# A causal convolution fed from PSUM, its history recomputed by the input matmul, in a hybrid decoder step on 8 cores

## The chip, the cores and the metric

The kernel runs on all 8 cores of one Trainium2 chip. Each core takes one of the 8 prompt sequences (2048 tokens) and 16 of the 128 sample sequences (8 tokens each), with its own copy of every weight; the cores exchange nothing. The metric is the device time of the slowest core, in microseconds (us). Five engines work side by side on a core and meet at semaphores: TensorE (PE), VectorE (DVE), ScalarE (ACT), GpSimd (POOL) and SyncE (SP). Each runs its own queue strictly in the order written.

## The reference, cut to what matters

One decoder layer with a mixer (RG-LRU and causal pooling) and a gated ConvFFN. The part around the change:

```python
h = rmsnorm(x, norm1_g)
z = jnp.einsum('bsd,de->bse', h, w_in)          # 1024 -> 1536
zx, zg, zp = z[..., :512], z[..., 512:1024], z[..., 1024:]
xc, new_lru_buf = causal_dwconv(zx, lru_buf, lru_conv_w, lru_conv_b)   # 4 taps, per channel
hl, h_last = rg_lru(xc, h0, lru_wa, lru_ba, lru_wx, lru_bx, lru_lambda)
lru_out = hl * jax.nn.gelu(zg)
pool_out, new_pool_buf = pool_mixer(zp, pool_buf, pool_w, pool_scale, start)
x = x + jnp.einsum('bse,ed->bsd', jnp.concatenate([lru_out, pool_out], -1), w_out)
# then rmsnorm, ffn_up (1024 -> 6144), 3-tap conv, gelu gate, ffn_down, final rmsnorm
```

The convolution is `y[t] = b + sum_j w[j] * zx[t + j - 3]`, j = 0..3. Before position 0 a prompt sees zeros. The last 3 rows of `zx` are an output.

## The kernel before

The tokens go through in three groups (`GROUPS`, L24): 768, 768 and 512 prompt tokens, the last one with the 128 sample tokens. Each group runs its mixer, the output projection (`wout_A`, `wout_B`), the FFN up part (`up_pair`) and the FFN down part (`down_final`), and its first norm is made during the FFN down part of the group before. A weight arena is shared by mixer and FFN, so the weights are loaded again for each group: `w_in` during the down part, `w_out` at the start of the mixer, `ffn_up` after the mixer (L834 makes POOL wait until all other queues have come to the mixer's end before it issues the first of these loads).

A group's mixer works through segments of columns (tokens lie along the free dimension, channels on partitions): two segments of 384 in groups 0 and 1, two of 256 and one of 128 sample tokens in group 2. A segment has four stages, closures of `mixer_segment`:

- `fronta`: 64 matmuls of `w_in` (`w_in_mm`, L453) give the four channel blocks of `zx` (c = 0..3), then the four of `zp` (g = 0..3), each block into one of the 8 PSUM banks. DVE copies a `zx` block into the SBUF tile `ext` (L479) behind 3 columns of history that POOL put there (L477); POOL saves the last 3 columns for the next segment (L481). ACT copies a `zp` block to SBUF (L495), with POOL copies of its history around it (L493, L496).
- `frontb`: 32 matmuls give the four blocks of `zg`; ACT makes the gelu of each into `gz[c]` (L595).
- `mid`: `stageC` makes the convolution on DVE, for c = 0, 1 and then for c = 2, 3: one TENSOR_SCALAR (tap 3 and bias, L505) and three SCALAR_TENSOR_TENSOR (L512) per block, all from `ext`. Then PE makes the pooling, g = 0..3, with 2, 4, 8 and 16 shifted matmuls and one more (L617, L619) per block, and ACT evicts each (L625). In the very first segment DVE adds a correction to each (L606, L610, L621).
- `back`: DVE casts the convolved blocks to bf16 (L525), PE makes the two gates (L528, L531), ACT their tanh (L538, L540), exp (L544) and sqrt (L553), DVE the scan (L559 to L586), POOL the product with `gz[c]` (L588).

The order is written out by hand (L812 to L823): for segment A and then B it is fronta(A), frontb(A), mid(A), the rest of the deferred first norms (`norm1_tail`, PE transposes L417 among them), fronta(B), back(A), frontb(B), mid(B), and so on, back(last). `gz[c]` has one buffer, so the gelu of the next segment waits until POOL has used the last one (L588).

Banks are handed out in turn when the program is built (`newbank`, L223). A bank is tracked with `excl=True`: whoever writes it waits for all its readers, and a reader waits for the readers before it. All ACT instructions of this kind are issued by one helper and carry its line, L320, in the profile; so do the DMAs with L910.

Of the kernel before, what the change touches and what calls it, by code (L numbers as in the profile page):

```python
# [118 lines left out]
def build_program():  # L119
# [40 lines left out]
    with es:  # L160
# [39 lines left out]
        stats_t = sb("stats", [128, 192])  # L200
        histx_t = sb("histx", [128, 4, 3])
# [20 lines left out]

        def newbank():  # L223
            b = banks[bank_rr[0] % 8]
            bank_rr[0] += 1
            return b
# [44 lines left out]
        h1T_a = cm.bf16([128, 8, GMAX])  # L271
        h1Tb = [T(h1T_a[:, :, i * 128:(i + 1) * 128]) for i in range(6)]
# [169 lines left out]
        def mixer_segment(gi, col0, L, S, Ls, tiles, kind, first_seq, last_prompt):  # L442
# [10 lines left out]
            def w_in_mm(m):  # L453
                bk = newbank()

                def mm(e, m=m, bk=bk):
                    ins = None
                    for kc in range(8):
                        ins = e.matmul(bk.ap[:, 0:L], lhsT=w_in_bf[:, kc, m * 128:(m + 1) * 128],  # L459
                                       rhs=h1T_a[:, kc, col0:col0 + L], start=(kc == 0), stop=(kc == 7))  # L460
                    return ins
                P.op("pe", mm, reads=h1 + [w_in_T[m // 6]], writes=[bk])
# [548 lines left out]
```

How the kernel before makes its waits and increments, by code:

```python
            def play(eng, q):  # L902
                own = sems[q.sem_key]
                for item in q.ops:
                    if item[0] == "wait":
                        eng.wait_ge(sems[item[1]], item[2])
                    elif item[0] == "op":
                        item[1](eng).then_inc(own, 1)
                    else:
                        eng.dma_start(out=item[1], in_=item[2]).then_inc(sems[item[3]], 16)
```

## Time and profile before

| | us |
|---|---|
| median of 2 runs (1194.39 to 1196.09) | 1195.24 |
| the profiled execution | 1196.07 |
| its span on the slowest core (core 7) | 1194.5 |
| spans of the 8 cores | 1169.3 to 1194.5 |
| busy PE / DVE / ACT / POOL on core 7 | 834.7 / 670.2 / 514.3 / 175.1 |
| mean granted PE clock on core 7 | 0.883 of full |

The profiled execution's time is 1.6 us above its span (launch and end). An engine's busy time is a sum over the whole span; the stages have different limits, so the rows below are read by stretch: in a timeline row stand the start, the time, the engine, the line, the operation with output and input, the count, and in brackets how long the engine sat idle before it and who released it.

### The profile page before, as it was taken

To read this page: it belongs to the slowest core of one execution; us is meant where nothing else is said; L and a number is where in the kernel's file an instruction comes from. 1 tells how busy PE (TensorE), PEld (TensorE's weight loads), DVE (VectorE), ACT (ScalarE), POOL (GpSimd) and SP (SyncE) were. 2 spreads that over 40 slices of the span, in tenths; PEclk is the share of its full clock that TensorE was granted. 3 is DMA by queue.
4 is the path that set the end of the run, shared out by engine and by line. 5 is a ranking of instruction groups with operands and counts; after the bars stand their busy time and mean duration, and the time that the engine had idled before them with its cause. 6 is when DMAs were issued, how large, how long until landed. Compare 5 with 4: busy or idle time off the path is not lost.

```text
span 1194.5 us, 17952 instructions; the slowest of 8 cores (1169.3 to 1194.5 us)
## 1 busy us (share of the span) xinstructions
PE 834.7 (70%) x5018; PEld 487.5 (41%) x5018; DVE 670.2 (56%) x1549; ACT 514.3 (43%) x1063; POOL 175.1 (15%) x299
## 2 busy tenths in 40 slices
PE   1285468988889767368988889795345665665595
PEld 1143135544434334134544444384124544454342
DVE  4045646988722224656887742236654777777622
ACT  5026445655515455444655534556323334334210
POOL 2212211112100012211121200032110111120000
PEclk9998678999989889678999999998667889989798
DMA  6750174888873420073898883240045656754002
GB/s 180 117 85 0 10 85 68 128 119 113 134 142 106 122 38 1 0 89 53 106 122 126 117 145 109 97 80 2 0 56 84 91 79 89 100 75 85 2 36 103
DMA packets 103425, 98.39 MB, mean 82 GB/s; under 512 B 4896, under 2 KB 85280, under 8 KB 103328
## 3 DMA queue, kind: packets, MB, share of 16 engines
q0 software_dynamic: 95984, 72.66, 43.5%
q1 hardware_dynamic: 7344, 24.59, 6.2%
q8 instruction: 43, 0.70, 0.2%
q14 instruction: 54, 0.44, 0.1%
HBM read 159.47 MB, written 10.41 MB: 142 GB/s over the span
## 4 chain that ended last, share of the span: by engine, by line
PE 34%; DMA 26%; DVE 14%; issue 12%; ACT 9%; POOL 3%; DVEq 1%; ACTq 0%; SPq 0%; POOLq 0%
DMA sb_arena<-ffn_up 22%; PE ps L762 15%; PE ps L675 10%; ACT sb_arena L320 7%; PE ps L459 6%; DVE sb_arena L696 3%; DVE sb_arena L582 2%; DMA sb_arena<-w_in 2%; POOL sb_arena L910 2%; DMA sb_wa_bd<-wa 2%; DVE sb_arena L741 1%; DVE sb_arena L572 1%; PE ps L617 1%; DVE sb_arena L706 1%; ACT L320 1%
## 5 line engine op out<-in xcount | busy, mean ns | idle before, releaser
L675 PE MATMUL ps<-sb_h2T,sb_arena 128*128 128x386 bf16 (+2 forms) x2304 | 381.1, 327 | 119.1 <-DVE sb_arena L696 52.1
L675 PEld LDWEIGHTS ps<-sb_h2T,sb_arena 128*128 128x128 bf16 x2304 | 231.7, 103 | 263.4 <-issue 151.9
L696 DVE SCALAR_TENSOR_TENSOR sb_arena<-ps,sb_vecs,sb_arena 128x384 f32<-128x384 f32 (+3 forms) x576 | 293.5, 564 | 78.9 <-ACT sb_arena L320 78.5
L320 ACT ACTIVATE sb_arena<-ps,sb_vecs 128x384 f32<-128x384 f32 (+4 forms) x404 | 224.1, 569 | 169.7 <-PE ps L675 150.0
L762 PE MATMUL ps<-sb_arena 128*128 128x512 bf16 x816 | 183.9, 388 | 17.2 <-DVE sb_arena L732 8.7
L320 ACT ACTIVATE sb_arena<-sb_X 128x1024 f32<-128x1024 f32 (+1 forms) x51 | 53.7, 1054 | 217.1 <-DVE sb_X L767 123.5
L459 PE MATMUL ps<-sb_arena 128*128 128x384 bf16 (+2 forms) x672 | 103.8, 322 | 53.0 <-ACT sb_arena L320 26.7
L910 POOL DMA_DIRECT2D sb_arena<-ffn_up x72 | 64.1, 891 | 450.2 <-DMA sb_arena<-ffn_up 302.0
L762 PEld LDWEIGHTS ps<-sb_arena 128*128 128x128 bf16 x816 | 81.2, 100 | 117.1 <-issue 26.4
L320 ACT ACTIVATE sb_arena<-ps 128x128 f32<-128x128 f32 (+5 forms) x106 | 41.8, 401 | 171.9 <-DVE sb_arena L732 57.4
L459 PEld LDWEIGHTS ps<-sb_arena 128*128 128x128 bf16 x672 | 67.4, 107 | 88.2 <-issue 63.2
L320 ACT ACTIVATE sb_arena<-sb_arena 128x384 f32<-128x384 f32 (+2 forms) x196 | 86.8, 453 | 2.7 <-DVE sb_arena L696 2.4
L433 PE MATMUL ps<-sb_ident,sb_arena 128*128 128x128 bf16 x184 | 18.8, 264 | 95.8 <-DVE sb_arena L396 95.8
L706 DVE TENSOR_TENSOR sb_arena<-sb_arena 128x384 bf16<-128x384 f32 (+1 forms) x144 | 72.6, 505 | 19.0 <-ACT sb_arena L320 18.9
L767 DVE TENSOR_TENSOR sb_X<-ps,sb_X 128x512 f32<-128x512 f32 x34 | 23.5, 691 | 95.0 <-PE ps L762 95.0
L643 PE MATMUL ps<-sb_arena 128*128 128x512 bf16 x272 | 71.5, 425 | 0.1
L433 PEld LDWEIGHTS ps<-sb_ident,sb_arena 128*128 128x128 bf16 x184 | 14.6, 118 | 103.2 <-issue 102.5
L479 DVE COPY sb_arena<-ps 128x384 f32<-128x384 f32 (+1 forms) x24 | 12.3, 514 | 57.1 <-PE ps L459 52.7
L643 PEld LDWEIGHTS ps<-sb_arena 128*128 128x128 bf16 x272 | 28.9, 108 | 37.6 <-issue 14.7
L528 PE MATMUL ps<-sb_arena,sb_wa_bd 128*128 128x384 bf16 (+2 forms) x28 | 9.8, 354 | 48.2 <-DVE sb_arena L525 47.5
L320 ACT ACT_TABLE_LOAD x30 | 38.5, 1283 | 11.0 <-POOL sb_arena L588 6.9
L741 DVE SCALAR_TENSOR_TENSOR sb_arena<-sb_arena,sb_vecs 128x128 f32<-128x128 f32 x96 | 33.7, 351 | 10.3 <-DVE sb_arena L737 0.5
(88 smaller groups left out, 645.2 us busy)
## 6 DMA issues: line engine op xcount, KB each, us to landing
sb_arena<-ffn_up POOLq DMA_DIRECT2D x72, 512.0 KB, 7.6
sb_arena<-ffn_down POOLq DMA_DIRECT2D x36, 512.0 KB, 9.6
sb_arena<-w_in POOLq DMA_DIRECT2D x6, 1536.0 KB, 16.7
y<-sb_arena SPq DMA_DIRECT2D x17, 512.0 KB, 2.8
sb_X<-xp SPq DMA_DIRECT2D x16, 512.0 KB, 5.9
sb_arena<-w_out POOLq DMA_DIRECT2D x3, 2048.0 KB, 15.5
sb_grep<-g2r SPq DMA_DIRECT2D x3, 512.0 KB, 4.4
sb_grep<-gfr SPq DMA_DIRECT2D x3, 512.0 KB, 3.3
```

Source lines behind the costliest of these rows:

```text
L320: return lambda e: e.activation(out=out, in_=in_, func=func, **kw)
L433: ins = e.transpose(out=bkb[:, kc * 128:(kc + 1) * 128], in_=xn.ap[:, kc * 128:(kc + 1) * 128], identity=ident_t[:, :])
L459: ins = e.matmul(bk.ap[:, 0:L], lhsT=w_in_bf[:, kc, m * 128:(m + 1) * 128], rhs=h1T_a[:, kc, col0:col0 + L], start=(kc == 0), stop=(kc == 7))
L582: P.op("dve", lambda e, st=st, hb=hb, init=init: e.tensor_tensor_scan(out=hb.ap[:, 0:L], data0=st["a"].ap[:, 0:L], data1=st["ti"].ap[:, 0: ...
L643: ins = e.matmul(bk.ap[:, :], lhsT=mixedT_a[:, kc, t * 128:(t + 1) * 128], rhs=w_out_bf[:, kc, half * 512:(half + 1) * 512], start=(kc == ...
L675: ins = e.matmul(bk.ap[:, 0:N], lhsT=upb[stg][:, gv, kc, j * 128:(j + 1) * 128], rhs=h2T_t[:, kc, 2 + c0 - hist: 2 + c0 + L], start=(kc == ...
L696: P.op("dve", lambda e, o_=o_, i_=i_, tap=tap, ch=ch: e.scalar_tensor_tensor(out=o_, in0=i_, scalar=vcol(V_FCW, tap * 48 + ch), in1=o_, op ...
L706: P.op("dve", lambda e: e.tensor_tensor(out=actT_a[:, pr, c0:c0 + L], in0=gb.ap[:, 0:L], in1=acc[:, 1, 0:L], op=ALU.mult), reads=[gb, aT[1 ...
L741: P.op("dve", lambda e, gv=gv, ch=ch, a3=a3, tap=tap, sh=sh: e.scalar_tensor_tensor(out=a3, in0=ue.ap[:, gv, :, 2 - sh:2 - sh + LS], scala ...
L762: ins = e.matmul(bk.ap[:, :], lhsT=actT_a[:, c, t * 128:(t + 1) * 128], rhs=wd_bf[:, c, half * 512:(half + 1) * 512], start=(c == 0), stop ...
L767: P.op("dve", lambda e, bk=bk, xs_=xs_: e.tensor_tensor(out=xs_, in0=bk.ap[:, :], in1=xs_, op=ALU.add), reads=[bk, X[t]], writes=[X[t]])
L910: eng.dma_start(out=item[1], in_=item[2]).then_inc(sems[item[3]], 16)
```

## The change

In prompt segments the copy to `ext` and the POOL history copies are gone. The matmul for a `zx` block takes 3 more columns on the left (`hist`), so that the 3 history columns of `zx` are computed again from the normed input `h1T`, which gets 3 columns in front; in the first segment of all there is no history (H = 0). Between groups POOL saves the last 3 columns of `h1T` (`h1hist`) and puts them back in front at the start of the next group, behind the issue of the `w_out` load in POOL's queue. `stageC` reads the bank itself: ACT makes tap 3 and bias, DVE the other three taps. A `zx` bank is held (`held_banks`) from `fronta` until `stageC` is recorded, and `newbank` passes it over. The sample segment stays as it was.

```diff
         def newbank():
-            b = banks[bank_rr[0] % 8]
-            bank_rr[0] += 1
-            return b
+            while True:
+                i = bank_rr[0] % 8
+                bank_rr[0] += 1
+                if i not in held_banks:
+                    return banks[i]
...
-            def w_in_mm(m):
+            H = 0 if (is_s or first_seq) else HX
+            def w_in_mm(m, hist=0):
...
-                        ins = e.matmul(bk.ap[:, 0:L], lhsT=w_in_bf[:, kc, m * 128:(m + 1) * 128],
-                                       rhs=h1T_a[:, kc, col0:col0 + L], start=(kc == 0), stop=(kc == 7))
+                        ins = e.matmul(bk.ap[:, 0:L + hist], lhsT=w_in_bf[:, kc, m * 128:(m + 1) * 128],
+                                       rhs=h1T_a[:, kc, HX + col0 - hist: HX + col0 + L], start=(kc == 0), stop=(kc == 7))
...
-                  bk = w_in_mm(c)
+                  bk = w_in_mm(c, hist=H)
...
-                      P.op("pool", lambda e, st=st, c=c: e.tensor_copy(out=st["ext"].ap[:, 0, 0:3], in_=histx_t[:, c, :]),
-                           reads=[histx[c]], writes=[st["ext"]])
-                      P.op("dve", lambda e, st=st, bk=bk: e.tensor_copy(out=st["ext"].ap[:, :, 3:3 + L], in_=as3(bk.ap[:, 0:L])),
-                         reads=[bk], writes=[st["ext"]])
-                      P.op("pool", lambda e, st=st, c=c: e.tensor_copy(out=histx_t[:, c, :], in_=st["ext"].ap[:, 0, L:L + 3]),
-                           reads=[st["ext"]], writes=[histx[c]])
+                      zxbank[c] = bk
+                      held_banks.add(banks.index(bk))
...
             def stageC(cs):
+                if not is_s:
+                    for c in cs:
...
+                        P.op("act", act_fn(st["acc"].ap[:, 0:L], bk.ap[:, H:H + L], AF.Identity, scale=vcol(V_CW, 3 * 4 + c),
+                                           bias=vcol(V_CB, c)), reads=[bk, vecs], writes=[st["acc"]])
+                    for j in (2, 1, 0):
+                        sh = 3 - j
+                        for c in cs:
...
+                            P.op("dve", lambda e, o_=o_, i_=i_, j=j, c=c: e.scalar_tensor_tensor(
+                                out=o_, in0=i_, scalar=vcol(V_CW, j * 4 + c), in1=o_, op0=ALU.mult, op1=ALU.add),
+                                reads=[bk, vecs], writes=[st["acc"]])
+                    for c in cs:
+                        held_banks.discard(banks.index(zxbank[c]))
+                    return
...
             P.dma("pool", "d_w", w_out_bf[:, :, :], w_out_v[:, :, :], writes=[w_out_T])
+            if gi > 0:
+                P.op("pool", lambda e: e.tensor_copy(out=h1T_a[:, :, 0:HX], in_=h1hist_t[:, :, 0:HX]),
+                     reads=[h1hist], writes=[h1T_hist])
```

**TensorE, first segment of group 1, from the last block of zg to the second pooling block.** ps0 to ps7 are the banks; the words in brackets name the engines' semaphores that the instruction waits for. Before, the zx blocks lay in ps4 to ps7:

```order
L459 MATMUL ps7<-sb_arena 128x384 [waits s_dve]
L459 MATMUL ps7<-sb_arena 128x384 x7
L617 MATMUL ps0<-sb_arena,sb_pws 128x384 [waits s_act]
L617 MATMUL ps0<-sb_arena,sb_pws 128x384
L619 MATMUL ps0<-sb_arena,sb_pwn 128x384
L617 MATMUL ps1<-sb_arena,sb_pws 128x384 [waits s_act]
```

Now, with the zx blocks in the same four banks:

```order
L469 MATMUL ps3<-sb_arena 128x384 [waits s_act]
L469 MATMUL ps3<-sb_arena 128x384 x7
L645 MATMUL ps4<-sb_arena,sb_pws 128x384 [waits s_dve,s_act]
L645 MATMUL ps4<-sb_arena,sb_pws 128x384
L647 MATMUL ps4<-sb_arena,sb_pwn 128x384
L645 MATMUL ps5<-sb_arena,sb_pws 128x384 [waits s_dve,s_act]
```

The zg blocks have moved from the zx banks to the zp banks (ps0 to ps3), and the pooling blocks from the zp banks to the zx banks, where each waits for the readers of a zx block: the tap on ACT and the three taps on DVE.

**ScalarE, second segment of group 1, from the last gelus to the first tanh.** Before:

```order
L320 ACTIVATE sb_arena<-ps2 128x384
L320 ACTIVATE sb_arena<-ps3 128x384
L320 ACTIVATE sb_arena<-ps4,sb_vecs 128x384
L320 ACTIVATE sb_arena<-ps5,sb_vecs 128x384
L320 ACTIVATE sb_arena<-ps6,sb_vecs 128x384
L320 ACTIVATE sb_arena<-ps7,sb_vecs 128x384
L320 ACTIVATE sb_arena<-ps0,sb_der 128x384
```

Now:

```order
L328 ACTIVATE sb_arena<-ps2 128x384
L328 ACTIVATE sb_arena<-ps3 128x384
L328 ACTIVATE sb_arena<-ps4,sb_vecs 128x384
L328 ACTIVATE sb_arena<-ps5,sb_vecs 128x384
L328 ACTIVATE sb_arena<-ps6,sb_vecs 128x384
L328 ACTIVATE sb_arena<-ps7,sb_vecs 128x384
L328 ACTIVATE sb_arena<-ps4,sb_vecs 128x384
L328 ACTIVATE sb_arena<-ps5,sb_vecs 128x384
L328 ACTIVATE sb_arena<-ps6,sb_vecs 128x384
L328 ACTIVATE sb_arena<-ps7,sb_vecs 128x384
L328 ACTIVATE sb_arena<-ps0,sb_der 128x384
```

The rows with only a bank as input are gelus, those with sb_der tanh. Four rows have been added between them: the first ps4 to ps7 are the convolution's tap 3, the second ps4 to ps7 the evictions of the pooling blocks that PE has written into the same banks in the meantime.

## Rows read from the trace of the kernel before

**Rows 1.** The page's chain that ended last, its shares by line.

```profile
DMA sb_arena<-ffn_up 22%; PE ps L762 15%; PE ps L675 10%; ACT sb_arena L320 7%; PE ps L459 6%; DVE sb_arena L696 3%; DVE sb_arena L582 2%; DMA sb_arena<-w_in 2%; POOL sb_arena L910 2%; DMA sb_wa_bd<-wa 2%; DVE sb_arena L741 1%; DVE sb_arena L572 1%; PE ps L617 1%; DVE sb_arena L706 1%; ACT L320 1%
```

**Rows 2.** Timeline of group 1, first segment up to the start of the second.

```profile
409.39 17.27 PE L459 MATMUL ps<-sb_arena 128*128 128x384 bf16 x96 [8.54 <-ACT sb_arena L320]
...
409.89 0.88 POOL L910 DMA_DIRECT2D sb_arena<-w_out  x1 [75.52 <-issue]
...
410.75 0.20 POOL L477 COPY sb_arena<-sb_histx 128x3 f32<-128x3 f32 x1
...
426.49 0.49 PE L617 MATMUL ps<-sb_arena,sb_pws 128*128 128x384 bf16 x2
...
426.75 0.49 ACT L320 ACTIVATE sb_arena<-ps 128x384 f32<-128x384 f32 x1 [0.69 <-PE ps L459]
...
432.03 1.04 PE L417 MATMUL ps<-sb_identf,sb_arena 128*128 128x128 f32 x8
...
445.63 12.71 PE L459 MATMUL ps<-sb_arena 128*128 128x384 bf16 x64 [3.03 <-ACT sb_arena L320]
```

**Rows 3.** Groups by line and form, whole span: busy us, mean ns, idle before.

```profile
L696 DVE SCALAR_TENSOR_TENSOR sb_arena<-ps,sb_vecs,sb_arena 128x384 f32<-128x384 f32 x288 | 160.6, 609 | 34.7 <-ACT sb_arena L320 34.3
L320 ACT ACTIVATE sb_arena<-ps,sb_vecs 128x384 f32<-128x384 f32 x192 | 128.5, 670 | 140.2 <-PE ps L675 140.2
...
L512 DVE SCALAR_TENSOR_TENSOR sb_arena<-sb_arena,sb_vecs 128x384 f32<-128x384 f32 x48 | 26.0, 608 | 0.0
...
L320 ACT ACTIVATE sb_arena<-ps 128x384 bf16<-128x384 f32 x16 | 7.9, 493 | 72.0 <-PE ps L459 48.1 <-POOL sb_arena L493 22.8 <-PE ps L531 1.1
```

**Rows 4.** Timeline of the FFN of group 1: four DVE taps from PSUM.

```profile
609.13 2.23 DVE L696 SCALAR_TENSOR_TENSOR sb_arena<-ps,sb_vecs,sb_arena 128x384 f32<-128x384 f32 x4
```

**Rows 5.** Stretch of group 1: us, PE, PEld, DVE, ACT, POOL busy, PE clock, DMA, GB/s.

```profile
445.60:449.80 4.20, 4.17 (x14) 1.95 (x15) 0.56 (x1) 0.00 (x0) 0.31 (x2) 0.50 0.02 4
450.50:458.00 7.50, 7.50 (x48) 4.50 (x46) 2.75 (x7) 1.48 (x3) 1.92 (x11) 1.00 0.00 1
```

**Rows 6.** Timeline of group 1, second segment, up to the first load of the FFN.

```profile
478.48 1.57 DVE L505 TENSOR_SCALAR sb_arena<-sb_arena,sb_vecs 128x384 f32<-128x384 f32 x2
479.59 0.49 ACT L320 ACTIVATE sb_arena<-ps 128x384 f32<-128x384 f32 x1 [1.51 <-POOL sb_arena L588]
...
487.09 1.16 DVE L525 CAST sb_arena<-sb_arena 128x384 bf16<-128x384 f32 x4
...
488.28 2.00 ACT L320 ACTIVATE sb_arena<-ps,sb_der 128x384 f32<-128x384 f32 x4 [5.66 <-DVE sb_arena L525]
...
508.67 0.94 POOL L910 DMA_DIRECT2D sb_arena<-ffn_up  x1
```

**Rows 7.** Timeline of group 0: pooling of the first segment; gelu and tanh of the second.

```profile
75.95 0.49 PE L617 MATMUL ps<-sb_arena,sb_pws 128*128 128x384 bf16 x2
76.21 0.49 ACT L320 ACTIVATE sb_arena<-ps 128x384 f32<-128x384 f32 x1 [0.81 <-PE ps L459]
...
83.85 10.56 PE L459 MATMUL ps<-sb_arena 128*128 128x384 bf16 x64
...
115.22 0.49 ACT L320 ACTIVATE sb_arena<-ps 128x384 f32<-128x384 f32 x1 [1.52 <-POOL sb_arena L588]
...
123.97 2.00 ACT L320 ACTIVATE sb_arena<-ps,sb_der 128x384 f32<-128x384 f32 x4 [5.65 <-DVE sb_arena L525]
```

**Rows 8.** Timeline of group 2: first segment, zp copies; second segment, gelu and tanh.

```profile
788.78 1.21 ACT L320 ACTIVATE sb_arena<-ps 128x256 f32<-128x256 f32 x4
...
790.14 1.04 PE L417 MATMUL ps<-sb_identf,sb_arena 128*128 128x128 f32 x8
...
796.87 0.39 ACT L320 ACTIVATE sb_arena<-ps 128x256 bf16<-128x256 f32 x1 [1.23 <-POOL sb_arena L493]
...
816.62 0.38 ACT L320 ACTIVATE sb_arena<-ps 128x256 f32<-128x256 f32 x1 [1.03 <-POOL sb_arena L588]
...
823.95 1.57 ACT L320 ACTIVATE sb_arena<-ps,sb_der 128x256 f32<-128x256 f32 x4 [1.61 <-PE ps L531]
```

More of the change, by code:

```diff
@@ L200, in build_program @@
         stats_t = sb("stats", [128, 192])
+        h1hist_t = sb("h1hist", [128, 8, 4], BF16)
+        h1hist = T(h1hist_t)
         histx_t = sb("histx", [128, 4, 3])
@@ L221, in build_program @@
         bank_rr = [0]
+        held_banks = set()
         def newbank():
-            b = banks[bank_rr[0] % 8]
-            bank_rr[0] += 1
-            return b
+            while True:
[3 more added lines that the diff above has]
+                    return banks[i]
         stat_i = [0]
@@ L270, in build_program @@
         w_in_T = [T(w_in_bf[:, :, 0:768]), T(w_in_bf[:, :, 768:1536])]
-        h1T_a = cm.bf16([128, 8, GMAX])
-        h1Tb = [T(h1T_a[:, :, i * 128:(i + 1) * 128]) for i in range(6)]
+        HX = 3
+        h1T_a = cm.bf16([128, 8, HX + GMAX + 1])
+        h1T_hist = T(h1T_a[:, :, 0:HX])
+        h1Tb = [T(h1T_a[:, :, HX + i * 128: HX + (i + 1) * 128]) for i in range(6)]
         xn1 = [T(cm.f32([128, D])) for _ in range(1)]
@@ L458, in mm @@
                     for kc in range(8):
-                        ins = e.matmul(bk.ap[:, 0:L], lhsT=w_in_bf[:, kc, m * 128:(m + 1) * 128],
-                                       rhs=h1T_a[:, kc, col0:col0 + L], start=(kc == 0), stop=(kc == 7))
-                    return ins
-                P.op("pe", mm, reads=h1 + [w_in_T[m // 6]], writes=[bk])
+                        ins = e.matmul(bk.ap[:, 0:L + hist], lhsT=w_in_bf[:, kc, m * 128:(m + 1) * 128],
+                                       rhs=h1T_a[:, kc, HX + col0 - hist: HX + col0 + L], start=(kc == 0), stop=(kc == 7))
+                    return ins
+                rd = h1 + [w_in_T[m // 6]]
+                if hist:
+                    rd.append(h1T_hist if col0 == 0 else h1Tb[col0 // 128 - 1])
+                P.op("pe", mm, reads=rd, writes=[bk])
                 return bk
@@ L823, in build_program @@
                     sg[k + 1][2]()
+            if not last_group:
+                P.op("pool", lambda e, npt=npt: e.tensor_copy(out=h1hist_t[:, :, 0:HX], in_=h1T_a[:, :, npt:npt + HX]),
+                     reads=[h1Tb[nt_p - 1]], writes=[h1hist])
             half_p = npt // 2
```

20 lines of the change are left out of this document (13 added, 7 removed).

## Prediction

> **What bounds the kernel now.** I read the chain that ended last first [rows 1]: over a fifth of the span is FFN weight loads, most of the rest FFN matmuls. The change touches none of that. It touches the mixer, so the question is whether a mixer's end moves what follows. It does, one for one: POOL issues the first FFN load of group 1 at 508.67 [rows 6], and by the wait at L834 not before every other queue has come to the mixer's end. So I read the mixers by timeline, row by row. In a first segment (A) of group 1 [rows 2] the reader is to see a PE relay: 96 matmuls from 409.39, pooling straight behind them from 426.49, straight behind that (432.03) the transposes of the deferred norm, and at 445.63 the next segment's matmuls, which waited for ACT to finish that norm. In the second segment (B) [rows 6] PE has done all its work early and DVE sets the pace: convolution from 478.48, casts at 487.09, tanh at 488.28, the rest of the chain to 508.67.
>
> **The change part by part.** Removed from DVE: 24 copies and 24 TENSOR_SCALAR. Moved to ACT: 24 taps. The remaining 72 taps stay on DVE and now read PSUM. A DVE tap of 384 columns costs 609 ns from PSUM in the FFN and 608 ns from SBUF here [rows 3], and four from PSUM in a row take 2.23, a pace of 0.54 [rows 4]: reading PSUM costs nothing. So DVE needs 12 x 0.54 = 6.5 for four blocks where it needed 487.09 - 478.48 = 8.6 [rows 6].
>
> The Trainium skill, "VectorE: DVE Perf Modes", section "The TRN2 errata", gives a VectorE instruction 62 cycles more from PSUM than from SBUF, 65 ns at its 0.96 GHz. By that page 12 taps would take 0.8 more per segment, an estimate, and the kernel some 5 more; the two groups of the trace, 609 against 608, do not bear it out, and the measurement decides.
>
> Three wide matmul columns in 384 are under 1% of a stretch in which PE mostly waits; I cost them at nothing. An ACT tap is the FFN's instruction of that shape, 0.67 [rows 3]; back to back I take 0.57 each, and DVE starts 0.8 after a tap's start (0.67 and an estimated 0.1 for the semaphore).
>
> What is not small is the order. The taps stand in ACT's queue behind the four gelus, so DVE, which used to convolve while PE was still at work, starts only after the last gelu. And the pooling blocks now go into the banks that the convolution reads, so PE, in whose queue transposes, next segment and gates stand behind the pooling, waits for the convolution. That is a new wait in each of six prompt segments.
>
> *Start of groups 1 and 2.* The first matmul waits for POOL's history copy behind the `w_out` issue (409.89 and 0.88). The nearest copy starts at 410.75 and takes 0.20 [rows 2]; with 24 instead of 3 elements I take 0.25 and 0.2 for the semaphore, so PE starts at 411.2, not 409.39: +1.8.
>
> *Group 1, A.* The last gelu (426.75 and 0.49 [rows 2]) ends at 427.24, shifted by 1.8 at 429.05. Taps from there; DVE from 429.85. Pairs of blocks alternate, so block 0 is through after five paces, at 429.85 + 4 x 0.54 + 0.6 = 432.6, block 1 at 433.15, blocks 2 and 3 after ten and eleven, at 435.85 and 436.4. PE stopped at 428.5, and after a stop it runs slowly: in the 4 us after the 3 us pause before 445.63 the granted clock was 0.50, in the next stretch 1.00 [rows 5]. Pooling block g has 3, 5, 9 and 17 matmuls; warm, one takes 0.165 (64 in 10.56 [rows 7]), cold twice that. Blocks 0 and 1 start at 432.8 and end cold at 435.4; block 2 starts at 436.1 and takes 2.0 (half cold), block 3 takes 2.9 warm: 441.0. The transposes, at 432.03 before, move by 9.0. Nothing behind them has slack: PE's 445.63 waited for ACT [rows 2]. Warm throughout it would be 8.3, cold to the end 10.
>
> *Group 1, B* (in the old times). The last gelu waits for POOL and ends at 480.08 [rows 6]. DVE has been idle since 478.48, starts at 480.9 and ends at 487.4: what the shorter convolution wins is lost to the later start. Block 2 is through at 486.9, pooling takes blocks 2 and 3 from 487.1, 1.9 and 2.9, to 491.9; then come the eviction (0.58) and the tanh, both behind it in ACT's queue: 492.7 instead of 488.28, +4.4. Warm +3.5, cold +5.5.
>
> *Group 0, A.* The last gelu ends at 76.70 [rows 7], DVE runs from 77.5 to 84.1, and only then do the corrections of the first segment start, each handed between PE and DVE. Pooling starts at 84.6 instead of 75.95, +8.65; it took 83.85 - 75.95 = 7.9, and the cold start after 8 us of rest adds some 1.4: +10.0 (8.7 to 11).
>
> *Group 0, B.* The same steps as in group 1 from a gelu that ends at 115.71 and a tanh at 123.97 [rows 7]: taps 115.7, DVE 116.5 to 123.05, block 2 at 122.5, pooling to 127.9, tanh at 128.55: +4.6 (3.6 to 5.8).
>
> *Group 2, A.* +1.8 at the start; 256 columns, for which I scale the pace to 0.41 (estimate). PE ends the segment's matmuls at about 788.4, the last gelu at 788.9, DVE from 789.6 to 794.5, pooling to 797.5; the transposes, at 790.14 [rows 8], are 7.4 late. But the gelus (from 788.78) and the copies of zp in B (796.87) were waiting for POOL, whose history copies now lie free; that gives back 1.3: +6.1 (5 to 7.5).
>
> *Group 2, B.* The gelu ends at 817.00, DVE runs from 817.7 to 822.5, pooling to 825.7. Then PE makes the sample segment's 64 matmuls, some 4.5 with ACT's eight copies behind them to 831.5, work that lay under the convolution before. The tanh, at 823.95 [rows 8], comes at 831.6: +7.6 (5 to 9). The sample segment itself is unchanged.
>
> Sum: 10.0 + 4.6 + 9.0 + 4.4 + 6.1 + 7.6 = 41.7, the ends 34 and 49. The profiled execution took 1196.07 (span 1194.5 and 1.6 around it), 0.8 above the median shown; 1196.07 + 41.7 = 1237.8, beside the median 1237.
>
> **The rivals.**
>
> *The saved DVE work decides.* If pooling in the zx banks were hidden, that is, if the convolution ended before PE comes to the pooling, only the savings would count: 2.1 in each of four segments of 384 and some 1.6 in each of two of 256, about 12, and 1184. For it: ACT and DVE are not full in the mixer. Against it: the taps cannot start before the last gelu, and that gelu waits for PE's last matmul before the pooling [rows 2], so in A the convolution always ends later than PE comes there. I see no way round this.
>
> *POOL freed.* On the faster side: ACT's 16 copies of zp of 384 columns waited 22.8 for POOL's history copies [rows 3], which run beside DVE taps with two SBUF inputs. If the slow POOL copies set the mixers' pace, all of that and the 12 above would come back: 1196 - 35 = 1161. This decides only if the gelus behind those copies wait for them; but the gelu at 426.75 and the one at 76.21 waited for PE [rows 2, 7], so I count 1.3 of it.
> The Trainium skill, "GPSIMD Engine Reference", section "8. Key points", says that POOL shares its SBUF interfaces with VectorE and contends with instructions that have two SBUF inputs; the waits in the trace agree with it, and it is the page that speaks for this rival.
>
> *Only a part reaches the end.* If the first segments' 25 is halved because something of the deferred norm or the copies of zp had slack that I do not see, and PE is warm in B (13 instead of 16.6), the sum is 24 at most, down to some 8: 1204 to 1220.
>
> *More than forecast.* PE stays cold in the broken pooling stretches, and the fixed order makes each wait pay again in the next block: 50 to 60, 1246 to 1256.
>
> **How the numbers follow.** The forecast (1222 to 1246): 0.76. More: 0.07. A part only: 0.10. The saved DVE work: 0.04. POOL freed: 0.03. A measurement of this kernel tells about 2% from no change, 24 us: 1171 and 1219. The forecast and the upper case are slower, with them a little of the partial case, 0.84; the rest of the partial case and the saved DVE work are within 2%, 0.13; POOL freed is faster, 0.03. The range 1212 to 1250 leaves out the two faster cases, the lower half of the partial one and the top of the upper one.
>
> **What would show it right or wrong.** Right: in each prompt segment the first pooling matmul of PE has an idle time before it that a DVE tap ends, 4 us or more in A; the first matmul of groups 1 and 2 is released by POOL; DVE taps of 609 ns from PSUM; the stretch from a group's first w_in matmul to its first FFN load is longer by 13 to 15 in each group, and the FFN stretches are as long as before. Wrong: pooling that starts where it did; a mixer longer by under 5; or FFN stretches that have changed, since I have no reason for that.

## The result, and the profile after

The changed kernel takes 1239.36 us (median of 11 runs) beside 1195.37 of the kernel before in the same session: ratio 1.0372, 95% interval 1.0336 to 1.0407, slower. The medians are over all executions, while the ratios here and below leave out the few in which the cores of one die were granted a lower clock (1287.70 of the 11 here, 1243.51 of the 10 before). The forecast was 1237, its range 1212 to 1250. The profiled execution took 1242.84 and has a span of 1241.3 on core 1, 46.8 over the 1194.5 of before. All of the first comparison below is between these two profiled executions. In the new line numbers `w_in` is L469, pooling L645 and L647, the deferred transposes L425, DVE's taps L525, the cast L553, the corrections L634 and L638, ACT's helper L328, DMAs L944.

First PE's waits by line and releaser (us in total, times, longest):

```profile
PE ps L645 <- DVE sb_arena L525: 43.4, 10, 12.5
...
PE ps L469 <- POOL sb_arena L500: 20.9, 2, 10.5
...
PE ps L645 <- DVE sb_arena L634: 8.5, 1, 8.5
```

The first and third rows are new kinds: pooling waits for taps of the convolution, and once for a correction. The second is the start of groups 1 and 2, where PE waited for ACT before and now for POOL; L500 is the row that follows the history copy. What a wait costs is read from the timeline. Group 1, first segment, with the rows that answer to [rows 2]:

```profile
419.98 1.15 ACT L328 ACTIVATE sb_arena<-sb_X,sb_stats 128x1024 f32<-128x1024 f32 x1 [0.36 <-DVE sb_stats L413]
...
422.33 0.88 POOL L944 DMA_DIRECT2D sb_arena<-w_out  x1 [74.77 <-issue]
423.20 0.24 POOL L826 COPY sb_arena<-sb_h1hist 128x24 bf16<-128x24 bf16 x1
...
423.58 18.23 PE L469 MATMUL ps<-sb_arena 128*128 128x387 bf16 x96 [10.36 <-POOL sb_arena L500]
...
441.91 0.49 ACT L328 ACTIVATE sb_arena<-ps 128x384 f32<-128x384 f32 x1 [0.82 <-PE ps L469]
442.29 2.35 ACT L328 ACTIVATE sb_arena<-ps,sb_vecs 128x384 f32<-128x384 f32 x4
443.06 6.43 DVE L525 SCALAR_TENSOR_TENSOR sb_arena<-ps,sb_vecs,sb_arena 128x384 f32<-128x384 f32 x12 [23.18 <-ACT sb_arena L328]
446.07 0.80 PE L645 MATMUL ps<-sb_arena,sb_pws 128*128 128x384 bf16 x2 [4.26 <-DVE sb_arena L525]
...
453.46 1.04 PE L425 MATMUL ps<-sb_identf,sb_arena 128*128 128x128 f32 x8
```

The reader is to see the relay that was gapless before: last gelu, four taps on ACT, DVE from 443.06, and PE standing 4.26 before the first pooling matmul. From the first `w_in` matmul to the transposes it is 29.88 where it was 22.64.

The wait for the history copy is read from the end of ACT's norm to the first matmul. Now it is 423.58 - 421.13 = 2.45. Before, the matmul came at 409.39 [rows 2] and the norm ended 0.71 ahead of it, at 408.68:

```profile
407.53 1.15 ACT L320 ACTIVATE sb_arena<-sb_X,sb_stats 128x1024 f32<-128x1024 f32 x1 [0.36 <-DVE sb_stats L405]
```

Group 1, second segment, with the rows that answer to [rows 6]:

```profile
501.60 0.49 ACT L328 ACTIVATE sb_arena<-ps 128x384 f32<-128x384 f32 x1 [1.52 <-POOL sb_arena L616]
...
502.83 6.43 DVE L525 SCALAR_TENSOR_TENSOR sb_arena<-ps,sb_vecs,sb_arena 128x384 f32<-128x384 f32 x12 [2.27 <-ACT sb_arena L328]
...
505.84 0.80 PE L645 MATMUL ps<-sb_arena,sb_pws 128*128 128x384 bf16 x2 [12.47 <-DVE sb_arena L525]
...
514.59 1.99 ACT L328 ACTIVATE sb_arena<-ps,sb_der 128x384 f32<-128x384 f32 x4
...
535.15 0.94 POOL L944 DMA_DIRECT2D sb_arena<-ffn_up  x1
```

From the end of the last gelu to the first tanh it is 514.59 - 502.09 = 12.50; before it was 488.28 - 480.08 = 8.20.

Groups 0 and 2, rows that answer to [rows 7] and [rows 8]:

```profile
66.37 10.63 PE L469 MATMUL ps<-sb_arena 128*128 128x384 bf16 x64 [0.84 <-DMA sb_arena<-w_in]
85.55 0.80 PE L645 MATMUL ps<-sb_arena,sb_pws 128*128 128x384 bf16 x2 [8.55 <-DVE sb_arena L634]
...
94.86 10.65 PE L469 MATMUL ps<-sb_arena 128*128 128x387 bf16 x64
...
126.40 0.49 ACT L328 ACTIVATE sb_arena<-ps 128x384 f32<-128x384 f32 x1 [1.52 <-POOL sb_arena L616]
139.26 1.04 ACT L328 ACTIVATE sb_arena<-ps,sb_der 128x384 f32<-128x384 f32 x2
...
822.14 0.59 PE L645 MATMUL ps<-sb_arena,sb_pws 128*128 128x256 bf16 x2 [3.30 <-DVE sb_arena L525]
...
828.90 1.04 PE L425 MATMUL ps<-sb_identf,sb_arena 128*128 128x128 f32 x8
...
854.31 0.38 ACT L328 ACTIVATE sb_arena<-ps 128x256 f32<-128x256 f32 x1 [1.14 <-POOL sb_arena L616]
868.54 1.56 ACT L328 ACTIVATE sb_arena<-ps,sb_der 128x256 f32<-128x256 f32 x4
```

By line and form, the rows that answer to [rows 3]:

```profile
L525 DVE SCALAR_TENSOR_TENSOR sb_arena<-ps,sb_vecs,sb_arena 128x384 f32<-128x384 f32 x36 | 19.3, 611 | 27.7 <-ACT sb_arena L328 27.7
...
L328 ACT ACTIVATE sb_arena<-ps 128x384 bf16<-128x384 f32 x16 | 7.9, 493 | 72.3 <-PE ps L469 72.3
```

A tap from PSUM takes 611 ns. ACT's zp copies of 384 columns no longer wait for POOL at all (22.8 before), yet ACT is idle as long ahead of them as before, 72.3 and 72.0: the wait has only changed its releaser. In group 2 the copies of 256 columns still wait for POOL, 0.28 to 0.67 at a time.

Where the 46.8 came from: the three mixers are longer by 42.1, counted from the second half of `w_in` in group 0 (66.37 to the first FFN load at 159.63) and from the end of ACT's norm ahead of the first matmul in groups 1 and 2. These are +12.9, +14.0 and +15.1. The rest is +2.5 at the start, where `w_in` landed later, and -2.9, +3.1 and +2.1 in the three FFN parts. These parts last 264.4, 264.9 and 318.1 before and 261.5, 268.0 and 320.1 now. In the eight other profiled executions below, whose FFN code is the same, they last 259.3 to 266.0, 260.5 to 273.1 and 314.8 to 323.0, so differences of this size are the spread of single executions.

### The profile page after: what moved, and what is told of

Its sections match the earlier page's. It is cut to its first block, busy times and chain, and to the rows that moved or that the text cites. A ratio compares the mean times of both kernels' runs of the same rounds, so it can differ in the third digit from the quotient of the medians.

```text
span 1241.3 us, 17827 instructions; the slowest of 8 cores (1205.9 to 1241.3 us)
## 1 busy us (share of the span) xinstructions
PE 845.3 (68%) x5018; PEld 488.4 (39%) x5018; DVE 647.0 (52%) x1501; ACT 528.2 (43%) x1091; POOL 160.3 (13%) x251
## 4 chain that ended last, share of the span: by engine, by line
PE 32%; DMA 23%; DVE 17%; issue 14%; ACT 9%; POOL 3%; DVEq 1%; ACTq 0%; SPq 0%; POOLq 0%
DMA sb_arena<-ffn_up 19%; PE ps L790 15%; ACT sb_arena L328 8%; PE ps L703 7%; PE ps L469 6%; DVE sb_arena L724 5%; PE ps L645 2%; DVE sb_arena L610 2%; DMA sb_arena<-w_in 2%; DVE sb_arena L734 2%; DMA sb_wx_bd<-wx 2%; POOL sb_arena L944 2%; DVE sb_arena L525 1%; DVE sb_arena L600 1%; DVE sb_arena L769 1%
## 5 line engine op out<-in xcount | busy, mean ns | idle before, releaser
L328 ACT ACTIVATE sb_arena<-ps,sb_vecs 128x384 f32<-128x384 f32 (+4 forms) x428 | 237.8, 574 | 216.1 <-PE ps L703 156.9
L790 PE MATMUL ps<-sb_arena 128*128 128x512 bf16 x816 | 183.7, 388 | 16.8 <-DVE sb_arena L760 9.1
L469 PE MATMUL ps<-sb_arena 128*128 128x384 bf16 (+4 forms) x672 | 107.7, 327 | 57.5 <-DMA sb_arena<-w_in 26.6
L328 ACT ACTIVATE sb_arena<-sb_X 128x1024 f32<-128x1024 f32 (+1 forms) x51 | 53.7, 1053 | 213.8 <-DVE sb_X L795 113.9
L790 PEld LDWEIGHTS ps<-sb_arena 128*128 128x128 bf16 x816 | 81.2, 100 | 116.4 <-issue 25.7
L944 POOL DMA_DIRECT2D sb_arena<-ffn_up x72 | 64.2, 892 | 446.9 <-DMA sb_arena<-ffn_up 311.0
L328 ACT ACTIVATE sb_arena<-ps 128x128 f32<-128x128 f32 (+5 forms) x106 | 42.2, 402 | 172.6 <-PE ps L469 85.1
L469 PEld LDWEIGHTS ps<-sb_arena 128*128 128x128 bf16 x672 | 66.9, 106 | 97.1 <-issue 71.8
L328 ACT ACTIVATE sb_arena<-sb_arena 128x384 f32<-128x384 f32 (+2 forms) x196 | 86.9, 454 | 2.1 <-DVE sb_arena L724 2.0
L525 DVE SCALAR_TENSOR_TENSOR sb_arena<-ps,sb_vecs,sb_arena 128x384 f32<-128x384 f32 (+4 forms) x72 | 35.5, 566 | 78.3 <-ACT sb_arena L328 78.3
L645 PE MATMUL ps<-sb_arena,sb_pws 128*128 128x384 bf16 (+1 forms) x180 | 39.2, 372 | 53.4 <-DVE sb_arena L525 43.4
L671 PE MATMUL ps<-sb_arena 128*128 128x512 bf16 x272 | 67.1, 406 | 0.1
L587 DVE SCALAR_TENSOR_TENSOR sb_arena<-sb_arena 128x384 f32<-128x384 f32 (+2 forms) x28 | 16.7, 616 | 66.2 <-ACT sb_arena L328 66.2
L645 PEld LDWEIGHTS ps<-sb_arena,sb_pws 128*128 128x128 bf16 x180 | 19.3, 113 | 70.6 <-issue 63.3
```

The costliest lines, as they stand in the source:

```text
L328: return lambda e: e.activation(out=out, in_=in_, func=func, **kw)
L469: ins = e.matmul(bk.ap[:, 0:L + hist], lhsT=w_in_bf[:, kc, m * 128:(m + 1) * 128], rhs=h1T_a[:, kc, HX + col0 - hist: HX + col0 + L], star ...
L525: P.op("dve", lambda e, o_=o_, i_=i_, j=j, c=c: e.scalar_tensor_tensor(out=o_, in0=i_, scalar=vcol(V_CW, j * 4 + c), in1=o_, op0=ALU.mult, ...
L645: ins = e.matmul(out3, lhsT=pws[:, g, :], rhs=src[:, :, 15 - k:15 - k + Ls], start=(k == 0), stop=False)
L671: ins = e.matmul(bk.ap[:, :], lhsT=mixedT_a[:, kc, t * 128:(t + 1) * 128], rhs=w_out_bf[:, kc, half * 512:(half + 1) * 512], start=(kc == ...
L790: ins = e.matmul(bk.ap[:, :], lhsT=actT_a[:, c, t * 128:(t + 1) * 128], rhs=wd_bf[:, c, half * 512:(half + 1) * 512], start=(c == 0), stop ...
```

## The experiments

What the runs gave, with the mixer of each group by one measure in every kernel: in group 0 from the first `w_in` matmul of the second half to the first FFN load, in groups 1 and 2 from the issue of the `w_out` load to the first FFN load (the issue comes 1.20 to 1.25 behind the end of the norm in all of them). The ratio is to the kernel before as measured in the same session, so ratios may be compared with each other, and the times given below less well. Group 0 carries some 1.6 of chance: its 64 matmuls took 10.6 where PE had rested 0.84 to 2.09 for the second half of `w_in`, and 12.0 to 12.3 where it had rested 2.50 to 3.63.

| kernel | ratio to before (95%) | group 0 | group 1 | group 2 | sum over before |
|---|---|---|---|---|---|
| before | 1 | 80.4 | 98.8 | 101.6 | |
| changed | 1.0372 (1.0336 to 1.0407) | 93.3 | 112.8 | 116.8 | +42.1 |
| late release | 1.0119 (1.0060 to 1.0178) | 91.6 | 101.7 | 106.9 | +19.5 |
| the same, second segments only | 1.0202 (1.0100 to 1.0304) | 91.4 | 108.2 | 113.1 | +31.9 |
| late release, corrections first | 1.0029 (0.9998 to 1.0059) | 78.1 | 102.0 | 107.1 | +6.3 |
| recomputed history only | 1.0019 (0.9983 to 1.0054) | 80.3 | 102.1 | 102.9 | +4.5 |
| before, banks held | 1.0060 (1.0029 to 1.0090) | 78.8 | 100.8 | 107.0 | +5.8 |
| early convolution from PSUM | 0.9896 (0.9857 to 0.9935) | 73.3 | 94.0 | 100.1 | -13.4 |
| the same again | 0.9875 (0.9841 to 0.9908) | 74.8 | 95.9 | 98.7 | -11.5 |
| early convolution from SBUF | 0.9901 (0.9867 to 0.9935) | 75.5 | 94.2 | 98.1 | -13.0 |

### Late release

The banks are given back behind the pooling loop, at the end of `mid`:

```diff
             def stageC(cs):
...
-                    for c in cs:
-                        held_banks.discard(banks.index(zxbank[c]))
                     return
...
             def mid():
...
+              held_banks.clear()
             def back():
```

> The changed kernel with one thing moved: the four zx banks are given back only after the pooling has taken its banks, so the pooling goes into the zp and gate banks and no longer into banks that the convolution reads. My theory (PE stands in its queue before the pooling until the taps are through) says that 40 of the 44 us go: what stays is the history copy behind the w_out issue, 1.75 at the start of groups 1 and 2, so 1195.4 + 3.5 = 1199, range 1193 to 1206, and the first pooling matmul of group 1 starts within 1 us of the last w_in matmul of its segment. Rival 1 (the later start of the taps behind the gelus, or the taps themselves, cost the time, wherever the pooling goes): 1225 to 1240. Rival 2 (only four banks in rotation while four are held): the banks are held longer here, so 1239 or above.

Measured 1213.94, ratio 1.0119: 30 of the 44 went, not 40, and the range 1193 to 1206 was missed. The timeline says where the theory held. Group 1, first segment (PE), and second segment (ACT):

```profile
440.21 0.49 PE L643 MATMUL ps<-sb_arena,sb_pws 128*128 128x384 bf16 x2
...
445.75 1.04 PE L425 MATMUL ps<-sb_identf,sb_arena 128*128 128x128 f32 x8
...
493.62 0.49 ACT L328 ACTIVATE sb_arena<-ps 128x384 f32<-128x384 f32 x1 [1.47 <-POOL sb_arena L614]
...
502.12 1.05 ACT L328 ACTIVATE sb_arena<-ps,sb_der 128x384 f32<-128x384 f32 x2 [3.11 <-PE ps L554]
```

Pooling follows the last `w_in` matmul without a gap, and gelu to tanh is 502.12 - 494.11 = 8.01, about the 8.20 of before. In group 0 it did not hold:

```profile
65.06 12.30 PE L469 MATMUL ps<-sb_arena 128*128 128x384 bf16 x64 [2.95 <-DMA sb_arena<-w_in]
85.91 0.80 PE L643 MATMUL ps<-sb_arena,sb_pws 128*128 128x384 bf16 x2 [8.55 <-DVE sb_arena L632]
```

The same 8.55 as in the changed kernel stands there, released by a correction (L632). In the first segment of all, PE does not wait for a bank alone: DVE makes the corrections behind the twelve taps in its queue, and the taps come behind the gelus. The expectation had left this out, although the prediction had named it. Rivals 1 and 2, at 1225 and 1239 or above, are out as they were priced. A smaller cost of having four banks in rotation is still open; the run with the banks held takes it up.

### Late release in the second segments only

```diff
-                    for c in cs:
-                        held_banks.discard(banks.index(zxbank[c]))
+                    if col0 == 0:
+                        for c in cs:
+                            held_banks.discard(banks.index(zxbank[c]))
                     return
...
+              held_banks.clear()
             def back():
```

> The changed kernel with the later release of the banks in the second segments alone; in the first segments pooling still goes into the zx banks. My terms for the three second segments were 4.6, 4.4 and 7.6, of which 3 in group 2 were the sample segment's work and may stay: 1239.4 - 16.6 = 1223, with the 3 left 1226; range 1219 to 1230. Rival (a stop of PE in a second segment is hidden, since DVE sets the pace there): 1235 to 1240. Rival (the loss is mostly in the second segments): below 1215.

Measured 1231.64, ratio 1.0202, with an interval so wide (1.0100 to 1.0304) that it says only "between the two". The profile decides. ACT in the second segment of group 1:

```profile
499.35 0.49 ACT L328 ACTIVATE sb_arena<-ps 128x384 f32<-128x384 f32 x1 [1.52 <-POOL sb_arena L617]
...
508.00 2.00 ACT L328 ACTIVATE sb_arena<-ps,sb_der 128x384 f32<-128x384 f32 x4 [2.03 <-PE ps L557]
```

That is 508.00 - 499.84 = 8.16. In all, gelu to tanh in the three second segments is 8.11, 8.16 and 9.22, where the changed kernel had 12.37, 12.50 and 13.85 and the kernel before 8.26, 8.20 and 6.95. So 13.2 of the loss lay in the second segments and was not hidden, and it was not most of the loss: both rivals are out. By the whole mixers 10.2 came back, and some 12 if one sets right the 1.7 by which group 0's `w_in` matmuls were slower here (12.30 against 10.63). In group 2 a loss of 2.3 stays, where the sample segment's matmuls are now between pooling and gates. In the first segment of group 1 PE still stands 4.33 for the taps.

### Late release, corrections first

As the late release, with scan and product of all four corrections in front of the convolution, each in tiles of its own:

```diff
             def mid():
+              if first_seq and not is_s:
+                  for g in range(4):
+                      P.op("dve", lambda e, g=g: e.tensor_tensor_scan(out=fixS4[g].ap, data0=ones16_t[:, :],
...
               stageC([0, 1])
               stageC([2, 3])
```

> The kernel with the late release, and the first segment's corrections (four pairs of a scan and a product on DVE, now in tiles of their own) recorded ahead of the convolution. With the late release alone, 14 us were left over the kernel before, 19 between the two profiled executions. My theory: 10 to 11 of them are one wait in group 0, where the first pooling matmul still stopped 8.55 us for a correction that stood behind the twelve taps in DVE's queue; the rest is the history copy, 1.75 twice, and group 2. So the first pooling matmul of group 0 comes within 1 us of the last w_in matmul, the stretch from the second half of w_in to the first FFN load is 81 to 83 instead of 91.6, and the ratio to the kernel before is 1.004 (1.000 to 1.010), some 1200 to 1204. Rival (in group 0 the loss is the later convolution itself, or the four gate banks): the ratio stays at 1.010 or above and the stretch at 88 to 92.

Measured 1202.25, ratio 1.0029 (0.9998 to 1.0059): as expected. PE in group 0:

```profile
66.05 12.29 PE L469 MATMUL ps<-sb_arena 128*128 128x384 bf16 x64 [2.85 <-DMA sb_arena<-w_in]
78.18 0.49 PE L644 MATMUL ps<-sb_arena,sb_pws 128*128 128x384 bf16 x2
```

The 8.55 are gone, and group 0 fell from 91.6 to 78.1, more than the expected 81 to 83. A part of that is no merit of the convolution: the pooling of this segment now takes 5.65 without a stop, while in the kernel before it takes 7.90 with three stops for corrections (0.79, 0.60 and 0.43), so the kernel before could win some 2.2 by the same move, which was not tried. With this allowed for, the convolution from PSUM in its late place costs some 6 us by the ratio and 8 to 9 by the mixers. The rest of the 44, some 38 by the ratio, was the order of two things, the release of the banks and the corrections.

### Recomputed history only

The banks aren't held, and `stageC` works from `ext` on DVE, as before (its part for prompt segments is taken out again):

```diff
-                      zxbank[c] = bk
-                      held_banks.add(banks.index(bk))
...
+                      P.op("dve", lambda e, st=st, bk=bk: e.tensor_copy(out=st["ext"].ap[:, 0, 3 - H:3 + L], in_=bk.ap[:, 0:H + L]),
+                           reads=[bk], writes=[st["ext"]])
```

> One half of the change alone: the three history columns are recomputed by w_in matmuls that are three columns wider, with the history copy at the group's start, but zx is still copied to SBUF by DVE and convolved there by DVE as before, and the banks go free with the copy. My theory: PE waits for nothing new, 1195.4 + 3.5 for the history copy, less what the POOL history copies gave back (0 to 3): 1197, range 1191 to 1203. Rival (the wider matmuls and the history handling carry the loss): above 1215.

Measured 1202.89, ratio 1.0019, or 1197.7 on the 1195.4 of the first session: as expected, and the rival is out. The wider matmuls and the history copy, less what the POOL copies gave back, are worth 2 us by the ratio (interval -2 to 6) and 4.5 by the mixers, not 44.

### The kernel before, with its banks held

`newbank` passes held banks over, as in the change, and the `zx` banks are held until the end of `mid`:

```diff
...
                   bk = w_in_mm(c)
+                  if not is_s:
+                      held_banks.add(banks.index(bk))
...
+              held_banks.clear()
             def back():
```

> The kernel before with one thing added: the four zx banks, though read early by the copies to SBUF, are kept out of the rotation until the pooling has taken its banks, as with the late release, so that the gates of the segment before have four banks instead of eight. My theory: the next segment's gate matmuls then wait 1 to 3 us for ACT to read the gates' banks, but the gelus behind them wait for POOL's products anyway; ratio 1.000, range 0.997 to 1.004. Rival (fewer banks is a cost of its own, beside the wait for the taps): 1.008 or above.

Measured 1203.11, ratio 1.0060 (1.0029 to 1.0090): between the two expectations. My theory's "nothing" is out, though the top of its range, 1.004, lies inside the interval, as does the rival's 1.008. Most of it is in group 2 (+5.3). PE, ACT and POOL in its first segment, and a row of PE in its second:

```profile
778.17 10.37 PE L463 MATMUL ps<-sb_arena 128*128 128x256 bf16 x80 [8.50 <-ACT sb_arena L324]
791.12 3.26 PE L463 MATMUL ps<-sb_arena 128*128 128x256 bf16 x16 [2.58 <-ACT sb_arena L324]
...
787.69 2.76 POOL L499 COPY sb_arena<-sb_histp 128x15 bf16<-128x15 bf16 x1
790.59 0.39 ACT L324 ACTIVATE sb_arena<-ps 128x256 bf16<-128x256 f32 x1 [3.43 <-POOL sb_arena L499]
...
823.74 1.04 PE L623 MATMUL ps<-sb_arena,sb_pws 128*128 128x256 bf16 x8 [1.78 <-ACT sb_arena L324]
```

I had looked for the cost at the gates of the segment before; it is at `zg`. With the `zx` banks out of the rotation `zg` goes into the `zp` banks, and these come free only with ACT's copies, one of which here waits 3.43 for a POOL history copy. That POOL copy took 2.76 beside six DVE taps with two SBUF inputs (787.93 to 790.39); the ones after 791, with DVE at rest, took 0.20. In the changed kernel the `zp` copies of this segment wait 0.67 for POOL at most, and `zg` follows without a gap. So this part is a cost of four banks together with the old POOL copies, and no part of the 44 that I can point to.

The second segment of group 2 has a part of its own. There the pooling cannot have the `zx` banks, goes into `zg` banks and waits for the gelus (1.48, 1.78 and 0.39, released by ACT), and the sample segment's matmuls and the gates stand behind it: gelu to tanh is 8.41 instead of 6.95. In the late release it is 9.05 and in the version with the corrections first 9.15, with the same kind of waits for gelus there (2.18 and 2.11 in the one, 2.64 and 1.00 in the other). So of the 2.1 or 2.2 that these leave in this segment, held banks alone make some 1.5, with nothing read from PSUM by the convolution.

### The early convolution, from PSUM and from SBUF

`stageC` moves from `mid` to `fronta`, behind the four zx blocks; the casts of `stageD` move to the end of `mid`; two accumulators serve by turns; the history copy goes ahead of the `w_out` load:

```diff
+            ACC = ("acc", "ext")[seg_ctr[0] % 2]
...
+              stageC([0, 1])
+              stageC([2, 3])
               for g, w in enumerate(POOL_W):
                   bk = w_in_mm(8 + g)
...
             def mid():
-              stageC([0, 1])
-              stageC([2, 3])
...
+              for c in range(4):
+                  casts(c)
             def back():
```

> A version that keeps the convolution from PSUM but takes it out of PE's way: ACT taps and DVE taps stand directly behind the zx matmuls, ahead of the zp copies and of the segment before, with a second accumulator in the tile that held the extended zx; the casts for the gates stand behind the pooling; the history copy stands ahead of the w_out issue. My theory: in second segments the convolution leaves the stretch in which DVE set the pace, so the first tanh comes right behind the gelus and the four pooling evictions, 482.4 instead of 488.3 in group 1 of the kernel before, 5.9 less; the same in group 0, about 2 less in group 2, which has the sample segment's matmuls ahead; in the first segments +0.9 twice for the history copy and -1.3 for POOL. 1195.4 - 13 = 1182, range 1172 to 1192. Rival (convolution from PSUM is dear in itself, or four held banks are): 1200 or above. Rival (another chain, ACT or PE, takes the place of DVE in the second segments): 1193 to 1199.

Measured 1188.76, ratio 0.9896: faster than both kernels, by 1.0% than the one before (0.65 to 1.4). ACT, PE and DVE in group 1:

```profile
405.57 1.15 ACT L328 ACTIVATE sb_arena<-sb_X,sb_stats 128x1024 f32<-128x1024 f32 x1 [0.36 <-DVE sb_stats L413]
407.88 17.46 PE L470 MATMUL ps<-sb_arena 128*128 128x387 bf16 x96 [8.96 <-POOL sb_arena L831]
...
450.17 5.91 DVE L528 SCALAR_TENSOR_TENSOR sb_arena<-ps,sb_vecs,sb_arena 128x384 f32<-128x384 f32 x11 [1.55 <-ACT sb_arena L328]
...
478.24 0.49 ACT L328 ACTIVATE sb_arena<-ps 128x384 f32<-128x384 f32 x1 [1.40 <-POOL sb_arena L622]
478.63 2.76 ACT L328 ACTIVATE sb_arena<-ps,sb_vecs 128x384 bf16<-128x384 f32 x4
481.28 1.05 ACT L328 ACTIVATE sb_arena<-ps,sb_der 128x384 f32<-128x384 f32 x2
```

The second segment's convolution is over at 456.1, beside PE's `w_in` matmuls, and the tanh comes 2.55 behind the last gelu instead of 8.20. That is 5.65 against the expected 5.9; in group 2 it is 5.23 instead of 6.95. The history copy ahead of the load in POOL's queue costs 0.45 instead of 1.74 in group 1 (first matmul 1.16 after the norm; 0.71 before, 2.45 in the changed kernel).

Is this the place or the PSUM? The same move in the kernel before, with `ext`, all 16 DVE operations and POOL's copies left as they were, and again the version from PSUM beside it. Beside the moved lines, the edit is the second accumulator:

```diff
             d["acc"] = T(cm.f32([128, LSEG]))
+            d["acc2"] = T(cm.f32([128, LSEG])) if s_ < 2 else T(arena_t[:, DZ1 + (s_ - 2) * LSEG: DZ1 + (s_ - 1) * LSEG])
...
+            ACC = ("acc", "acc2")[seg_ctr[0] % 2]
```

> The kernel before with the position alone changed: zx is still copied to SBUF and convolved there by DVE with all 16 operations, but these stand directly behind the zx copies of their own segment, ahead of the segment before, with a second accumulator, and the casts behind the pooling. Nothing is recomputed and nothing is read from PSUM. My theory (the gain of the early convolution is its place: it leaves the stretch in which DVE sets the pace in the second segments, and lies beside PE's work): the same 5.7 in groups 0 and 1 and about 2 in group 2, 13 in all, perhaps a little less because DVE has 10.7 us of copies and taps per segment instead of 6.5: ratio 0.990, range 0.986 to 0.994. Rival (reading PSUM, the tap on ACT and the lighter POOL are what made the early version faster): 0.995 or above.

> The version with the early convolution from PSUM again, unchanged, beside the one from SBUF on the same chip. By the theory of place the two differ by less than 0.4%: 0.990 again, range 0.986 to 0.994; by the rival this one alone is near 0.990 and the other at 0.995 or above.

Measured 0.9901 from SBUF (1189.13 us) and 0.9875 from PSUM (1182.77 us); the intervals overlap by far. ACT in group 1 of the version from SBUF:

```profile
479.74 0.49 ACT L321 ACTIVATE sb_arena<-ps 128x384 f32<-128x384 f32 x1 [1.80 <-POOL sb_arena L595]
...
482.68 1.52 ACT L321 ACTIVATE sb_arena<-ps,sb_der 128x384 f32<-128x384 f32 x3
```

Gelu to tanh is 2.45 here. The gain is the place (that of the convolution and of the casts, which moved along in both versions and were not tried alone). What reading from PSUM adds, 0.26%, is less than these runs tell from nothing.

## Why the prediction was right, point by point

The mechanism was right: PE stands before the pooling until the taps are through, and the late release with the corrections first takes most of the loss away. The sum was right for the mixers, 41.7 against 42.1, and better than its terms, which is partly luck: group 2, A is 2.0 over its forecast, group 0, A 1.3 and group 2, B 0.7 under. In the whole time it is 1239.36 against 1237, or 1242.84 against 1237.8 for the profiled execution; 4.7 of the 46.8 between the two profiled executions lie outside the mixers. In the table A is measured from the group's start (in group 0 the first matmul of the second half of `w_in`, else the end of the norm) to the last gelu of B, and B from that gelu to the tanh:

| step | forecast | measured |
|---|---|---|
| group 0, A | 10.0 | 8.7 |
| group 0, B | 4.6 | 4.1 |
| group 1, A | 9.0 | 9.6 |
| group 1, B | 4.4 | 4.3 |
| group 2, A | 6.1 | 8.1 |
| group 2, B | 7.6 | 6.9 |

- **History copy.** Forecast +1.8; 2.45 instead of 0.71 from norm to first matmul, +1.74. Right.
- **Taps.** ACT's four in 2.35, DVE 0.77 behind the first, twelve in 6.43 (forecast 6.5): right, and 611 ns from PSUM beside 608 from SBUF.
- **Group 0, A.** The mechanism was right: pooling took 9.31 (forecast 9.3). The start was 1.5 early, since the second half of `w_in` landed 0.84 after PE stopped, not 2.87, and the 64 matmuls took 10.63 instead of 12.24. In the late release, with 12.30, the pooling came 8.78 later than before; the forecast was 8.65.
- **Group 1, A.** The transposes moved by 9.0, as forecast. The pooling with its stops took 0.9 less than forecast, because the third block already ran warm (8 matmuls in 1.46, as before); the `w_in` matmuls took 0.97 more, to the end of the last gelu. The two errors cancel. The other 0.6 of the table came between the transposes and B's last gelu.
- **Group 2, A.** Mis-sized by 2.0. The transposes came 9.1 later, not 6.1. The `w_in` matmuls took 13.2 where I carried over 12.3, and from the last tap to the end of the pooling it was 4.2 where I had 3.0, since PE was at half clock there (granted clock 0.50 from 822.00 to 826.40, in the rows at the end). The POOL relief (forecast 1.3) was there: the gelus came 2.0 sooner after the first matmul. But the transposes follow the pooling, not the gelus; 1.1 of the relief came back only in the next segment.
- **Second segments.** 4.1, 4.3 and 6.9, and the late release gave back 4.1, 4.5 and 4.8. What stays in group 2 is the sample segment's matmuls ahead of the gates, as the prediction had it, behind a pooling that then waits for gelus, which it did not have.
- **Rivals.** The saved DVE work and POOL freed were there in the rows (12 taps in 6.43, no more waits of the 384-column copies for POOL) and decided nothing. "Only a part" is out: each term reached the end.
- **What would show it.** Pooling waits in A of 8.55, 4.26 and 3.30: the last is under the 4 that I had asked for, and the first was released by a correction, not by a tap. From first matmul to first FFN load the mixers are longer by 12.9, 12.3 and 13.4, two of them under the "13 to 15": in groups 1 and 2 the wait for the history copy lies ahead of that matmul, and in group 0 the 64 matmuls were 1.6 faster. The FFN parts differ by -2.9, +3.1 and +2.1, which the prediction would have counted against itself; by the spread of these parts over the other executions they tell nothing.
- **Slips in the working.** None decides anything. FFN matmuls are 25% of the chain in [rows 1], the largest part of the rest but not most of it. Group 0, B by the same steps as group 1, B comes to +4.4, not +4.6. The upper end of "only a part" is 12.5 + 13 = 25.5, not 24. The 0.57 for an ACT tap back to back stood on no row; four took 2.35, 0.59 each.

## What to carry to other kernels

Reading PSUM in place saves instructions but makes the bank's life as long as its last reader, and an in-order PE queue turns that into a stop of everything behind: before a copy is removed, look at which matmul gets the bank next. The same convolution from PSUM cost 44 us with the pooling queued for its banks, under 10 in the same late place once the banks and the corrections were out of PE's way, and gained 12 to 15 beside the `w_in` matmuls, where the one from SBUF gained 12 as well. So first ask where in each queue a piece of work stands, and then how many instructions it has. A small copy that the first matmul needs belongs ahead of a load issue on its queue (it cost 0.45 there instead of 1.74).

## What the runs showed of the hardware

The clock rows of the start of group 1, kernel before and changed kernel (stretch, length, busy time of PE, PEld, DVE, ACT and POOL, granted clock, DMA share, GB/s), and the pooling of the changed kernel; the last row is the second execution of the early convolution, its first 96 matmuls of group 1:

```profile
409.40:413.40 4.00, 4.00 (x16) 1.98 (x17) 0.56 (x1) 0.00 (x0) 1.38 (x4) 0.61 0.45 151
413.40:417.40 4.00, 4.00 (x27) 2.38 (x26) 2.09 (x5) 0.00 (x0) 0.90 (x6) 1.00 1.10 202
```

```profile
446.00:450.70 4.70, 4.20 (x18) 1.95 (x19) 3.49 (x7) 1.16 (x2) 0.20 (x1) 0.70 0.00 0
...
423.60:427.60 4.00, 4.00 (x13) 1.88 (x14) 0.00 (x0) 0.00 (x0) 0.00 (x0) 0.50 1.01 230
427.60:431.60 4.00, 4.00 (x24) 2.23 (x22) 0.00 (x0) 0.00 (x0) 0.00 (x0) 0.90 1.10 206
822.00:826.40 4.40, 3.77 (x18) 2.35 (x19) 3.54 (x11) 0.95 (x2) 0.20 (x1) 0.50 0.01 4
```

```profile
402.10 18.68 PE L470 MATMUL ps<-sb_arena 128*128 128x387 bf16 x96 [9.08 <-POOL sb_arena L831]
```

A granted clock of 0.50 is the lower of TensorE's two levels, 1.2 GHz, and 1.00 the upper, 2.4 GHz; a figure between them is a stretch with some of each.

In this pair of executions the wait for the history copy cost more than itself, which I had not expected. PE had rested 10.36 instead of 8.54; then it ran at 0.50 and 0.90 in two stretches of 4 us where it had 0.61 and 1.00. The first 96 matmuls took 18.2 instead of 17.3. The three columns are not the cause: in the early convolution, with the same columns and a rest of 8.96, the 96 took 17.46. But the length of the rest doesn't settle it either. In the second execution of that kernel PE rested 9.08 and the 96 took 18.68, at 0.50 and 0.79; with the late release in the second segments only it rested 10.25 and ran at 0.51 and 1.00. So the 0.9 may as well be the chance of one execution, and what sets the length of the half clock these runs do not show.
